# Attention's values as seven block products for eight, before the keys, with four sums of x kept in DRAM

**Profiler page.** The page is one execution under the profiler, slowest core; times in us unless marked ns, Lnnn a source line. Parts: engine busy times, 40 slices in busy tenths (PEclk is TensorE's granted clock), DMA queues, the critical chain, the costliest instruction groups (busy, mean ns, idle before and its releaser), DMA issues.

```text
span 2804.9 us, 39262 instructions
## 1 busy us (share of the span) xinstructions
PE 2763.9 (99%) x15081; PEld 2394.4 (85%) x15081; DVE 1779.4 (63%) x2241; ACT 1159.9 (41%) x1539; POOL 54.9 (2%) x134
## 2 busy tenths in 40 slices
PE   8999999999999999999998999999999999999998
PEld 7888888888788888888877999999999788888887
DVE  6222245454335646642347888888888999999994
ACT  6222234343332223322346566566665433333333
POOL 1000000000000000000000000000000000000000
PEclk9999999999999999999999999999999999999999
DMA  7323233323233232552222464556457955555532
GB/s 272 105 93 102 90 104 105 105 90 120 90 120 105 90 113 91 169 184 96 84 75 91 173 224 167 193 202 215 166 202 292 369 201 208 208 221 221 198 136 104
DMA packets 173923, 434.43 MB, mean 155 GB/s; under 512 B 10393, under 2 KB 10506, under 8 KB 164106
## 3 DMA queue, kind: packets, MB, share of 16 engines
q1 hardware_dynamic: 141176, 362.90, 37.0%
q10 hardware_dynamic: 32658, 70.32, 6.7%
HBM read 354.55 MB, written 78.64 MB: 154 GB/s over the span
## 4 chain that ended last, share of the span: by engine, by line
PE 94%; DVE 2%; DMA 1%; ACT 1%; issue 0%; POOL 0%; ACTq 0%; POOLq 0%; DVEq 0%
PE acc L1899 16%; PE acc L1901 16%; PE acc L1900 16%; PE acc L2236 7%; PE acc L2239 7%; PE acc L2238 7%; PE aux L2266 3%; PE aux L2270 3%; PE aux L2268 3%; PE acc L2266 3%; PE acc L2270 3%; PE acc L2268 3%; PE aux L1920 1%; DMA flat<-in_w_down 1%; PE aux L2009 1%; DMA hid_scratch<-staged 1%
## 5 line engine op out<-in xcount | busy, mean ns | idle before, releaser
L1192 DVE TENSOR_TENSOR wlo<-raw,whi 128x2048 fp32r<-128x2048 f32 x128 | 293.3, 2291 | 499.4 <-ACT whi L740 498.3
L1034 ACT ACTIVATE fhi<-flat 128x1024 fp32r<-128x1024 f32 x340 | 359.7, 1059 | 444.0 <-PE acc L2239 152.7
L1658 DVE TENSOR_TENSOR flo<-flat,fhi 128x1024 fp32r<-128x1024 f32 x340 | 414.2, 1220 | 97.4 <-ACT fhi L1034 96.1
L1899 PE MATMUL acc<-act_hi,whi 128*128 128x512 f32 x1088 | 432.4, 397 | 0.5 <-DVE act_lo L1196 0.5
L1901 PE MATMUL acc<-act_hi,wlo 128*128 128x512 f32 x1088 | 425.0, 391 | 0.0
L740 ACT ACTIVATE whi<-raw 128x2048 fp32r<-128x2048 f32 x128 | 244.5, 1910 | 435.8 <-PE acc L1901 427.2
L1900 PE MATMUL acc<-act_lo,whi 128*128 128x512 f32 x1088 | 424.2, 390 | 0.0
L1901 PEld LDWEIGHTS acc<-act_hi,wlo 128*128 128x128 f32 x1088 | 204.2, 188 | 43.9
L1899 PEld LDWEIGHTS acc<-act_hi,whi 128*128 128x128 f32 x1088 | 204.4, 188 | 43.3 <-issue 2.4
L1900 PEld LDWEIGHTS acc<-act_lo,whi 128*128 128x128 f32 x1088 | 204.6, 188 | 39.5
L2236 PE MATMUL acc<-t_hi,fhi 128*128 128x256 f32 x768 | 218.3, 284 | 2.7 <-DVE flo L1658 2.7
(11 more groups left out here) (362 smaller groups left out, 5666.9 us busy)
## 6 DMA issues: line engine op xcount, KB each, us to landing
raw<-in_w_in SPq DMA_DIRECT2D x80, 1024.0 KB, 5.1
flat<-in_w_up SPq DMA_DIRECT2D x64, 1024.0 KB, 7.9
flat<-in_w_down SPq DMA_DIRECT2D x64, 1024.0 KB, 5.2
hid_scratch<-staged ACTq DMA_DIRECT2D x114, 512.0 KB, 6.7
side_P<-hid_scratch SPq DMA_DIRECT2D x56, 1024.0 KB, 7.4
raw<-in_w_out SPq DMA_DIRECT2D x16, 1024.0 KB, 5.2
gates_scratch<-gate_out ACTq DMA_DIRECT2D x10, 1024.0 KB, 3.9
raw<-in_w_ckv SPq DMA_DIRECT2D x8, 1024.0 KB, 14.6
```

Of the source, the lines that this page charges most:

```text
L1034: nc.scalar.activation(tiles(fhi[ring(b, n)][:], down), unit_source(down, n), ACT.Copy).then_inc(unit_hi, 1)
L1192: nc.vector.tensor_tensor(wlo[n % 2][:], raw[n % 4][:], whi[n % 2][:].bitcast(F32), ALU.subtract).then_inc(lo_ready, 1)
L1658: nc.vector.tensor_tensor(tiles(flo[ring(b, n)][:], down), unit_source(down, n), tiles(fhi[ring(b, n)][:], down).bitcast(F32), ALU.subtrac ...
L1899: nc.tensor.matmul(dst, s_hi, v_hi, start=first, stop=False)
```

**Starting point.**

| | before |
|---|---|
| time, median of 3 runs | 2807.78 us (2805.6 to 2808.27) |
| profiled execution, its time | 2806.94 us |
| profiled execution, span | 2804.9 us |
| PE busy | 2763.9 us (99%) |
| PE weight load busy | 2394.4 us (85%) |
| DVE busy | 1779.4 us (63%) |
| ACT busy | 1159.9 us (41%) |
| share of PE in the chain that ended last | 94% |
| DMA | 434.43 MB, mean 155 GB/s |

**Task.**

```python
h = rms_norm(x, norm_mix[l])                 # x: 512 tokens x 2048
z = h @ w_in[l]
aq, ak, av, mqk, mv, mo, mi, mf, ga, gm = split_cols(z)   # aq, ak, av: 1024 columns each
att = diff_attention(aq, ak, av, lam, slopes)             # 8 heads; needs all of aq, ak and av
...
x = x + jnp.square(jax.nn.relu(hf @ w_up[l])) @ w_down[l]
```

**Change tried.** The two blocks of the values become one product by seven for eight. It is cut by rows of the contraction into two passes (`values_0`, `values_1`) of 14 units with 12 matmuls of 512 columns, 2 x 14 x 12 = 336 matmuls for 2 x 192 = 384. Each pass multiplies quarters of x (4 k-tiles x 256 tokens) by weight tiles of 512 columns. The four sums of x that a pass needs (P5, P6, P3, P7) are made on VectorE beside the two blocks of the queries, split into high and low parts, and stored to DRAM (1 MB each, eight stores); five of them are loaded back into three places, three are still in their place when they are used. The values come before the keys, not behind them. Weight pieces are split as in the down product, with the same eight sums of weights for each pass. ScalarE copies four of the products out of PSUM, VectorE adds the other ten. The other edits shift the counts of semaphores.

```diff
+SUM_PLACE = {"P5": 2, "P6": 0, "P3": 1, "P7": 1}
+SUM_ORDER = ("P5", "P6", "P3", "P7")
+SUM_STORES = (2, 4, 2)
...
+    sum_place = [at(f"sum_place{i}", (R, R + 8 * KB, R2 + 16 * KB)[i], [P, 2, 4, 256], F32R) for i in range(3)]
+    sums_dram = nc.dram_tensor("sums_scratch", [2, 4, P, 2, 4, 256], F32).ap()
...
-        wide_blocks(w_in_v, G_QK, C_Q, 0, 4)
-        wide_blocks(w_in_v, G_V, C_V, 0, 2)
+        def load_wide(slot, b, first_column, ready, count):
+            k = 8 * (slot // 2) + 4 * b.rows + 2 * (slot % 2)
+            sp.wait_ge(ready, count)
+            sp.dma_start(tiles(flat[slot][:], True), w_in_v[:, k:k + 2, first_column:first_column + 2 * BLK]).then_inc(raw_loaded[slot], 16)
+        def load_sum(rows, name, p, used):
+            sp.wait_ge(unit_used, used)
+            sp.dma_start(place_at(p), sums_at(rows, name)).then_inc(place_loaded(p), 16)
+        def key_load(j, g):
+            load(G_K + 4 * j + g, g, w_in_v[:, GR * g:GR * g + GR, C_Q + (2 + j) * BLK:C_Q + (3 + j) * BLK])
+        wide_blocks(w_in_v, G_Q, C_Q, 0, 2)
+        for slot in range(4):
+            load_wide(slot, values_0, C_V, lo_ready, G_K - 3 + slot)
+        load_wide(0, values_1, C_V, unit_lo, values_0.units(9))
+        load_wide(1, values_1, C_V, unit_lo, values_0.units(10))
+        for i in range(STAGES):
+            sp.wait_ge(stage_stored[i], 16 * SUM_STORES[i])
+        load_sum(0, "P3", 0, values_0.units(6))
+        load_sum(1, "P6", 1, values_0.units(8))
+        load_wide(2, values_1, C_V, unit_lo, values_0.units(13))
+        load_wide(3, values_1, C_V, unit_lo, values_0.units(14))
+        load_sum(1, "P7", 2, values_0.units(10))
+        load_sum(1, "P5", 0, values_0.units(UNITS))
+        load_sum(1, "P3", 1, values_1.units(6))
+        for g, lo in enumerate((9, 10, 13, 14)):
+            sp.wait_ge(unit_lo, values_1.units(lo))
+            key_load(0, g)
+        for g in range(4):
+            key_load(1, g)
...
-        plain_blocks(B_QK, G_QK, 2, lambda i, m: aqT[:, ds(i * 4 + m, 1), :])
-        plain_blocks(B_QK + 2, G_QK + 8, 2, lambda i, m: akT[:, ds(i * 4 + m, 1), :])
-        score_operands_hi(0, first=True)
-        plain_blocks(B_V, G_V, 2, lambda i, m: av[:, m, ds(i * BLK, BLK)])
+        def wide_copy(b, name, tile):
+            half, side_ = LAND[name]
+            i = PRODUCTS.index(name)
+            act.wait_ge(unit_used, b.units(2 * i + 2))
+            if b.first or i:
+                act.wait_ge(pair_free, b.pairs(i))
+            for k, bank in enumerate(bank_pair(1 - b.rows, name)):
+                ins = nc.scalar.activation(tile(half, k, side_), bank[:], ACT.Copy)
+            ins.then_inc(pair_free, 1)
...
+        def sum_hi(rows, name):
+            p = SUM_PLACE[name]
+            act.wait_ge(sum_ready, 4 * (1 - rows) + SUM_ORDER.index(name) + 1)
+            nc.scalar.activation(sum_place[p][:, 0], sum_f[p][:], ACT.Copy).then_inc(side_hi, 1)
+        def store_sum(rows, name):
+            p = SUM_PLACE[name]
+            act.wait_ge(side_lo, 4 * (1 - rows) + SUM_ORDER.index(name) + 1)
+            act.dma_start(sums_at(rows, name), place_at(p)).then_inc(stage_stored[p], 16)
+        for j in range(2):
+            for g in range(4):
+                if 4 * j + g < 7:
+                    split(G_Q + 4 * j + g + 1)
+                if g == 0:
+                    if j:
+                        store_sum(1, "P7")
+                    sum_hi(1 - j, "P5")
+                    sum_hi(1 - j, "P6")
+                elif g == 1:
+                    sum_hi(1 - j, "P3")
+                    store_sum(1 - j, "P5")
+                    store_sum(1 - j, "P6")
+                elif g == 2:
+                    store_sum(1 - j, "P3")
+                else:
+                    sum_hi(1 - j, "P7")
+            if j:
+                act.wait_ge(granule_used, G_K - 1)
+                unit_split_hi(values_0, 0, True)
+                unit_split_hi(values_0, 1, True)
+            for m in range(4):
+                evac(B_Q + j, m, G_Q + 4 * j + 3, aqT[:, 4 * j + m, :], acc[m][:])
+        store_sum(0, "P7")
+        act.wait_ge(granule_used, G_K)
+        for n in range(2, UNITS):
+            if n in (5, 9, 11):
+                wide_copy(values_0, {5: "P1", 9: "P6", 11: "P7"}[n], value_tile)
+            unit_split_hi(values_0, n, True)
+        for n in range(UNITS):
+            if n == 3:
+                wide_copy(values_0, "P3", value_tile)
+            unit_split_hi(values_1, n, True)
+        act.wait_ge(unit_used, values_1.units(12))
+        split(G_K)
+        act.wait_ge(unit_used, values_1.units(UNITS))
+        for j in range(2):
+            for g in range(4):
+                split(G_K + 4 * j + g + 1)
+                if j and g == 0:
+                    act.wait_ge(bank_free[0], freed(B_K, 0))
+                    score_operands_hi(0, first=True)
+            for m in range(4):
+                evac(B_K + j, m, G_K + 4 * j + 3, akT[:, 4 * j + m, :], acc[m][:])
...
+        def unit_split_lo(b, n, down):
+            dve.wait_ge(unit_hi, b.units(n + 1))
+            nc.vector.tensor_tensor(tiles(flo[ring(b, n)][:], down), unit_source(b, down, n),
+                                    tiles(fhi[ring(b, n)][:], down).bitcast(F32), ALU.subtract).then_inc(unit_lo, 1)
+        def weight_sum(b, which, down):
+            kind, u = which[0], int(which[1])
+            low = 2 + u
+            first, second = piece_of(u, 0, down), piece_of(u, 1, down)
+            third, fourth = piece_of(low, 0, down), piece_of(low, 1, down)
+            t = tiles(mix_of(b, u)[:], down)
+            if kind == "b":
+                dve.wait_ge(raw_loaded[low], b.loads())
+                dve.wait_ge(mix_w_ready, b.sums(2 * u + 1))
+            if kind == "d":
+                dve.wait_ge(mix_w_ready, b.sums(2 * u + 2))
+            if down:
+                out, p, q, op = {"a": (first, second, first, ALU.subtract), "b": (t, fourth, first, ALU.subtract),
+                                 "c": (second, fourth, second, ALU.subtract), "d": (third, third, t, ALU.subtract)}[kind]
+            else:
+                out, p, q, op = {"a": (first, first, second, ALU.subtract), "b": (t, fourth, first, ALU.subtract),
+                                 "c": (second, second, fourth, ALU.add), "d": (t, third, t, ALU.subtract)}[kind]
+            nc.vector.tensor_tensor(out, p, q, op).then_inc(mix_w_ready, 1)
...
+        def x_sum(rows, name):
+            f, f1, f2 = sum_f[SUM_PLACE[name]], sum_f[SUM_PLACE["P5"]], sum_f[SUM_PLACE["P6"]]
+            done = 4 * (1 - rows) + SUM_ORDER.index(name)
+            def hi(row, half):
+                return x_quarter(act_hi, rows, row, half).bitcast(F32)
+            def lo(row, half):
+                return x_quarter(act_lo, rows, row, half).bitcast(F32)
+            terms = {"P5": ((lo(0, 1), lo(1, 1), ALU.add), (f[:], hi(0, 1), ALU.add), (f[:], hi(1, 1), ALU.add)),
+                     "P6": ((f1[:], hi(0, 0), ALU.subtract), (f[:], lo(0, 0), ALU.subtract)),
+                     "P3": ((hi(1, 0), f2[:], ALU.subtract), (f[:], lo(1, 0), ALU.add)),
+                     "P7": ((lo(0, 0), lo(0, 1), ALU.subtract), (f[:], hi(0, 0), ALU.add), (f[:], hi(0, 1), ALU.subtract))}[name]
+            stored = {"P5": 1 - rows, "P6": 1 - rows, "P3": 2 * (1 - rows), "P7": 2 * (1 - rows) + 1}[name]
+            if stored:
+                dve.wait_ge(stage_stored[SUM_PLACE[name]], 16 * stored)
+            if done:
+                dve.wait_ge(sum_ready, done)
+            for a, b, op in terms[:-1]:
+                step(nc.vector.tensor_tensor(f[:], a, b, op))
+            a, b, op = terms[-1]
+            nc.vector.tensor_tensor(f[:], a, b, op).then_inc(sum_ready, 1)
+        def x_sum_lo(rows, name):
+            p = SUM_PLACE[name]
+            dve.wait_ge(side_hi, 4 * (1 - rows) + SUM_ORDER.index(name) + 1)
+            nc.vector.tensor_tensor(sum_place[p][:, 1], sum_f[p][:], sum_place[p][:, 0].bitcast(F32), ALU.subtract).then_inc(side_lo, 1)
+        def wide_land(b, name, tile):
+            half, side_ = LAND[name]
+            i = PRODUCTS.index(name)
+            dve.wait_ge(unit_used, b.units(2 * i + 2))
+            dve.wait_ge(pair_free, b.pairs(i))
+            for k, bank in enumerate(bank_pair(1 - b.rows, name)):
+                ins = nc.vector.tensor_tensor(tile(half, k, side_), bank[:], tile(half, k, side_), ALU.add)
+            ins.then_inc(pair_free, 1)
+        dve.wait_ge(xT_hi_ok, KD)
+        dve.wait_ge(xT_lo_ok, KD)
+        dve.wait_ge(granule_used, G_Q)
+        for j in range(2):
             for g in range(4):
-                split(G_QK + g + 1, i, 4)
+                if 4 * j + g < 7:
+                    split(G_Q + 4 * j + g + 1)
+                if g == 0:
+                    x_sum(1 - j, "P5")
+                    x_sum(1 - j, "P6")
+                elif g == 1:
+                    x_sum(1 - j, "P3")
```

(195 more changed lines are left out.)

29 lines of the change are left out of this document (15 added, 14 removed).

**Forecast.** The prediction took TensorE to bound the kernel where the change acts. From 2807.8 us it took 10.9 us for 48 fewer matmuls and added 0.6 us for the seams, giving 2797.5 us, range 2795.0 to 2802.5 us.

**Outcome.** The edit hardly moved the run time (-0.39%).

| | before | after |
|---|---|---|
| time, median of 6 runs | 2805.74 us (2804.75 to 2808.27) | 2795.39 us (2794.73 to 2796.48) |
| ratio to before | | 0.9961 (0.9949 to 0.9974) |
| profiled execution, its time | 2806.94 us | 2796.48 us |
| profiled execution, span | 2804.9 us | 2794.4 us |
| PE busy | 2763.9 us | 2753.4 us |

The kernel became faster by 10.35 us (2805.74 - 2795.39). The median of before is of six runs here; the one given further up, 2807.78 us, was of the first three of them, and lay 2.04 us higher.

The account below looks back on a forecast made before the run.

Parts of the forecast that it names:

- the level from which the gain was taken off: Whole kernel: starting time of 2807.8 us, from which 10.9 us were taken and to which 0.6 us were added.
- the price of the seams: Changes of form from queries to values and from values to keys: all seams together cost 0.6 us.
- TensorE bounds the stage: Value blocks: 43.52 us apart, 192 matmuls at 0.2267 us each; 48 of 384 fall away, 10.88 us.
- The down product already runs this form at that pitch: Down product: blocks of 168 matmuls 38.08 us apart, so two value passes take 76.16 us in place of 87.04.
- The eight sums of x, their eight stores and five loads are hidden: Beside the two query blocks: about 28 VectorE operations of 1.22 us, 34 us, lie beside TensorE's path.
- The end of the queries is the tightest place: Queries to values: P7 waits for P3's store, first unit split about 157.5 us, TensorE ends 159.7, 2 us left.
- the return to plain granules for the keys: Seam from values to keys: claimed to have about as little room as the end of the queries, 2 us.
- The strongest counter-case: First seam and three loads: 1 MB transfers hold TensorE's work some 17 us, ending at 2814 us; slower chance 0.03.

**Why the forecast of the difference was right and its level too high.**

The kernel became faster by 10.35 us between medians of six runs each, and by 10.99 us (2806.38 - 2795.39) counted from the median of 26 further runs of the kernel before. The cause is one thing: 48 of the values' 384 matmuls fewer, at 0.2267 us each, 10.88 us, in a stage where TensorE never waits. With the 48 matmuls put back, and all the rest of the change left in, the kernel took 2806.65 us, a ratio of 0.9999 (0.9990 to 1.0008) to the kernel before; with the values' plain blocks only moved ahead of the keys it took 2806.66 us, again 0.9999. What failed is the level from which the gain was taken off, and the price of the seams.

Point by point:

- *TensorE bounds the stage, and a matmul of 512 columns costs 0.2267 us there.* Right. From the last copy out of PSUM of the first query block to the last copy of the sixth block (queries, values and keys are two blocks each) it took 207.29 us for 218.17, and 48 x 0.2267 is 10.88. The 0.39 us that the profile gives as the duration of one such matmul would have made 18.7 us: it is the duration of a pipelined instruction, and the distance from start to start is what a matmul costs. The Trainium skill's page "TensorE: Matmul & The Clock Gate", section "Back-to-back issue gap", has 518 cycles for 512 columns at the full clock as the isolated gap, 216 ns, and 131 ns for a sustained stream of pairs of weight load and matmul. These float32r matmuls, each with its own weight load, stand 227 ns apart, so the measured row decides.
- *The down product already runs this form at that pitch, so splits and sums of weights stay hidden.* Right. In the two passes VectorE keeps ahead although it adds ten of the fourteen products as well: between 60 and 340 us it is busy 153.84 us where it was 71.10, and TensorE 279.48 where it was 279.49.
- *The eight sums of x, their eight stores and five loads are hidden.* Right. With the 13 transfers left out the distance between the two copies was the same 207.29 us, and the time 2795.26 us for 2795.39. The sums themselves were left in; that they are hidden is shown with the 48 matmuls put back, where the distance was 218.17 us as before the change.
- *The end of the queries is the tightest place, with 2 us to spare behind a chain of store, last sum of x (P7) and split of the first unit.* The place was right, the size and the reason half so. The chain ran as laid out and about 1 us late (P7's sum done at 155.1 for 153.8 us, the first unit split at 158.4 for 157.5; the store in it took 7.7 us for the 6.7 assumed). But the step left out that ScalarE has to copy the first two query banks behind these splits before TensorE may write them: they were free at 159.1 us, TensorE came at 160.1. With one more 1 MB store in this chain, ScalarE's splits and copies came 3.7 us later, counted from the first query block, and TensorE stopped for 2.7 us, on that copy. The spare time was 1.0 us.
- *The seams together cost 0.6 us.* They cost nothing: from the end of the queries to the end of the sixth block it is 163.77 us for 174.65 before, and the difference is the 10.88 us of the matmuls alone. That the return to plain granules for the keys has about as little room as the first seam was right: 1.0 us.
- *The level, 2807.8 us less the gain, and a range down to 2795.0 us.* This is the step that failed: the first term of the sum was too large, and the range left no room for that. The sum started from a median of three runs, 2807.78 us, as if it were exact; three more runs brought it to 2805.74, and 26 further runs of the same kernel, taken beside the experiments, gave 2806.38, between 2805.52 and 2808.9. So 2797.5 us was 2.1 us too high: 2.04 from the start, 0.6 from the seams, less the 0.5 by which the whole time fell short of the stage's 10.88. The range reached 2.5 us below the forecast. The median of the six runs, 2795.39 us, stands 0.4 us above its low end, but two of them (2794.73 and 2794.76 us) lie under it; the ratio's 0.9961 of 2805.74 us, 2794.8 us, does so too. The three runs of before already spread over 2.7 us, and the low end should have made room for that: about 2793 us, an estimate from 2795.0 less the 2.04 us by which the start fell. That the gain and the forecast of it agree within 0.1 us, 10.35 for 10.3, is in part luck: the seams' 0.6 us that did not occur made up for the 0.5 us by which the whole time fell short of the stage.

The strongest counter-case, transfers of sums that hold the first unit and three products, some 17 us, did not occur: TensorE has no wait in the two passes. Even one store more in front of the last sum moved the time by 5.3 us only, 2.7 us of it seen in the trace; what the rest is stays open.

**What to carry to other kernels.**

Where an engine is never idle in a stage, as TensorE here, take the price of its instructions from the distance between two events that repeat (here the copies that close a block), and a change's gain is the count that falls away times that price; what was added elsewhere was free here because it kept its lead. At each change of form, follow every wait of the first instruction behind it, also the one for the bank it writes, and through the queue of the engine that frees that bank: the spare time is the least of them. And give a forecast of a time the spread of the runs it starts from: a difference can be right to half a microsecond while the level is off by two.

**What the runs showed of the hardware that I had not expected.**

- A 1 MB store of P3's place to DRAM took 7.7 us beside a load and 3.9 us alone. After the change P3's store was issued at 143.6 us on ScalarE's queue, 1.1 us behind a 1 MB load of weights on SyncE's queue, and released VectorE at 151.4, 7.7 us later. In the run with one more store behind it, that second store had no other transfer beside it and took 3.9 us. The two issues, after the change:

```profile
...
142.50 0.37 SPq L591 DMA_DIRECT2D flat<-in_w_in  x1
...
```

```profile
...
143.64 0.33 ACTq L956 DMA_DIRECT2D sums_scratch<-sum_place  x1
...
```

The DMA issues of the stage after the change, with the median time to landing (us):

```profile
...
raw<-in_w_in SPq DMA_DIRECT2D x19, 1024.0 KB, 5.1
sums_scratch<-sum_place ACTq DMA_DIRECT2D x8, 1024.0 KB, 4.7
...
sum_place<-sums_scratch SPq DMA_DIRECT2D x5, 1024.0 KB, 8.7
```

The Trainium skill's page "DMA: Bandwidth & Descriptors", section "Issuing engines are not separate DMA queues", says that transfers started by different engines run on the same 16 DMA engines and interleave; the trace agrees with it, as far as two stores show it, by the 7.7 and 3.9 us.
- Far behind the change, in the down product, TensorE's waits for x_half differ from trace to trace although only counts of semaphores were changed there: 5.8 us before, 5.4 after, 4.4 with the values only moved, 4.3 with one more store. A difference of a microsecond between two profiled spans of this kernel need not come from what was changed.
